# A two-block transformer step whose weights are laid out on the host as the kernel's chunks use them

## The chip, the cores and the metric

The kernel runs on one core of one Trainium2 chip. The metric is the device time of one execution in microseconds. A core has TensorE (PE, with its weight load PEld), VectorE (DVE), ScalarE (ACT), GpSimd (POOL) and SyncE (SP). SP and ACT issue transfers on hardware queues (q1 is SP's and q10 is ACT's in the profile), POOL on the software queue q0; all of them are carried out by the same 16 DMA engines.

## The reference, cut to what matters

Two blocks run one after the other on `x` (512 tokens, 1024 wide, float32). The first has an adaptive modulation, two kinds of attention and a mixture of 16 experts. The second has two layers, each with a mixer (convolution and latent attention; sparse attention) and a two-matrix MLP.

```python
mod = silu(c) @ ada_w + ada_b                        # 1024 -> 6 * 1024
h = rmsnorm(x, norm1_g) * (1.0 + scale1) + shift1
proj = h @ w_in                                      # 1024 -> 5128
merged = sigmoid(ga) * (o_fox @ w_branch_fox) + sigmoid(gb) * (o_sb @ w_branch_sb)
x = x + gate1 * (merged @ w_out)
h2 = rmsnorm(x, norm2_g) * (1.0 + scale2) + shift2
for e in range(16):                                  # top 1 group, top 2 experts of it
    act = silu(h2 @ w_gate[e]) * (h2 @ w_up[e])      # 1024 -> 512
    out = out + combine[:, e:e + 1] * (act @ w_down[e])
x = x + gate2 * out
for layer in range(2):
    x = x + rms_norm(mixer(rms_norm(x)), norm_mix_post[layer])
    x = x + rms_norm(relu(h @ mlp_w1[layer]) ** 2 @ mlp_w2[layer], norm_mlp_post[layer])
```

## The kernel before

All weights stay in HBM and are streamed once. A chunk is 4 k-tiles of 128 rows by 512 columns (`KK = 4`, `W = 512`), 1 MB, 8 KB in each of 128 partitions. `tall(w, k0, c0)` cuts it out of a weight matrix in its natural layout, and `load` and `halves` send it into one of the four slots of `RING`; SP waits (`chunk_begun`, or `low_ready` in the mixture) until the slot's last chunk has been used.

```python
def tall(w, k0, c0, kk=KK, width=W):
    return w[k0 * P:(k0 + kk) * P, c0:c0 + width].rearrange("(t p) n -> p t n", p=P)
```

So a partition's 8 KB come from four rows of the matrix, 2 KB from each. From a slot, ACT casts a half chunk to fp32r (line 970, in the mixture line 1186) and DVE takes the remainder (lines 2657 and 3051); PE multiplies high and low parts (line 1729).

**Start.** SP issues two 1 MB chunks of `ada_w`, then `x` (2 MB, line 556), a 2 MB pair of `ada_w` chunks (line 553), two more chunks, another pair (line 560), then the first chunks of `w_in`. ACT issues `c` and the identity (line 857), then eight groups of vectors, `c` again and two masks (line 860), 13 transfers in all; only then does it go on to its first instruction (line 881). When `x` is in, ACT and DVE make its norm (lines 1008, 1009, 2796, 2797), PE transposes the rows (line 1823), multiplies the second pair of `ada_w` chunks (line 1794), turns rows of modulation into columns (lines 1835, 1803), and the first projection begins (line 1729). POOL then issues eleven late loads (line 1530), five of them narrow strips of weights for `SW`.

**Mixture.** For each expert SP loads two gate chunks and two up chunks into `RING` (line 616) when the same chunk of the expert before has been split. `w_down` goes through ACT's queue into a buffer of its own, `DNW`, which holds one expert: ACT issues both halves (line 1217) as soon as the expert before has finished with the buffer, and PE reads the first half in the first eight matmuls of line 2246 and the second half in the next eight.

```python
def expert_down_weights(e, m):
    act.dma_start(DNW[:, :, m * W:(m + 1) * W], tall(a["expert_w_down"][0, e], 0, m * W)).then_inc(expert_down_in[m], 16)
```

`DNW` is `[128, 4, 1024]`, so a half is four runs of 2 KB in each partition. POOL stores an expert's result and loads the rows of a later one, 512 KB each, per expert. Experts beyond the 16 regular tiles ("spare") are loaded by SP in a loop that the routing decides on; no transfer of that loop is in the trace.

**After the mixture** the same ring serves the second block. SP also issues some fourteen small constants and the compression weights `CWS` (line 666), the latter in pieces of 256 bytes.

Of the kernel before, what the change touches and what calls it, by code (L numbers as in the profile page):

```python
# [29 lines left out]
P = 128  # L30
D = 1024
T = 512
NT = T // P
ND = D // P
W = 512
KK = 4
# [67 lines left out]

MLA0 = 0
AHEAD = 16

# [57 lines left out]
def program(nc, a, out):  # L165
# [210 lines left out]
    expert_down_in = loaded, loaded_rest  # L376
    DOWN_IN0 = 32, 16 * (len(VECS) + 2)
    HIT1 = PT[:, 0, :, :]
# [155 lines left out]
    with block as blk:  # L534

        @blk.sync
        def _(sp):
# [11 lines left out]
            ada = a["ada_w"][0]  # L549
# [13 lines left out]
            sp.dma_start(GATE1, a["ada_b"][:, 2 * D:3 * D]).then_inc(mod_io, 16)  # L563
            w_in = a["w_in"][0]
            w_cols = [0, 512, 1024, 1544, 2056, 2568]
            halves(CH["qkv"], w_in, w_cols[0])
# [30 lines left out]
            for half in range(2):  # L597
                n = CH["gates"] + 6 * half
                halves(n, w_in, 3080 + half * W)
                load(n + 2, tall(a["w_branch_fox"][0], 0, half * W))  # L600
# [6 lines left out]
                halves(n + 3, w_in, 4104 + half * W)  # L607
                load(n + 5, tall(a["w_branch_sb"][0], 0, half * W))
            for half in range(2):
                halves(CH["wout"] + 2 * half, a["w_out"][0], half * W)  # L610

            def expert(at_, w, e, k0, c0):

                n = CH["moe"] + at_
                sp.wait_ge(low_ready, part_no("wout", 2 * at_ + 2) if at_ < SLOTS else part_no("moe", 2 * (at_ - SLOTS) + 2))
                sp.dma_start(slot(n), tall(w[0, e], k0, c0)).then_inc(arrived[n % SLOTS], 16)

            for e in range(EXPERTS):
                for m in range(4):
                    expert(GU_AT[e] + m, a["expert_w_gate"] if m < 2 else a["expert_w_up"], e, KK * (m % 2), 0)  # L620
            for half in range(2):
                expert(LAST_DOWN + half, a["expert_w_down"], EXPERTS - 1, 0, half * W)

            sp.wait_ge(routed, 3)
            n_spare = sp.value_load(TAB[0:1, 7:8], min_val=0, max_val=SPARE)
            with sp.Fori(0, SPARE) as g:
                with sp.If(g < n_spare):
                    e = sp.value_load(TAB[0:1, bass.ds(g, 1)], min_val=0, max_val=EXPERTS - 1)

                    sp.wait_ge(down_done, (EXPERTS + g) * 2)  # L630
                    for m, (w, k0, c0) in enumerate([("expert_w_gate", 0, 0), ("expert_w_gate", KK, 0),
                                                     ("expert_w_up", 0, 0), ("expert_w_up", KK, 0),
                                                     ("expert_w_down", 0, 0), ("expert_w_down", 0, W)]):
                        src = a[w][0, bass.ds(e, 1), k0 * P:(k0 + KK) * P, c0:c0 + W]
                        sp.dma_start(SPW[:, m], src.rearrange("a (t p) n -> p (a t) n", p=P)).then_inc(spare_in, 16)
            aw = a["a_w_in_2"][0]
            for g in range(5):
                halves(CH["ain"] + 2 * g, aw, g * W)
            qup = a["a_w_q_up_2"][0]
            load(CH["qup"], tall(qup, 0, 0))  # L640
            load(CH["qup"] + 1, tall(qup, 4, 0, 2), 2)
            load(CH["qup"] + 2, tall(qup, 0, W, 6, 256), 6, 256)
            load(CH["kvup"], tall(a["a_w_kv_up_2"][0], 0, 0, 2, 1024), 2, 1024)
            for half in range(2):
                halves(CH["aout"] + 2 * half, a["a_w_out_2"][0], half * W)

            def mlp(layer):
                w1, w2 = a["mlp_w1_2"][layer], a["mlp_w2_2"][layer]
                with sp.Fori(0, 2) as i:
                    for g in range(4):  # L650
                        for h in range(2):
                            load(CH[f"up{layer}"] + 2 * g + h,
                                 w1[h * KK * P:(h + 1) * KK * P, bass.ds(i * (4 * W) + g * W, W)]
                                 .rearrange("(t p) n -> p t n", p=P), turn=i, per_turn=8)
                with sp.Fori(0, 2) as i:
                    for m in range(8):
                        load(CH[f"down{layer}"] + m, w2[m * KK * P:(m + 1) * KK * P, bass.ds(i * W, W)]
                             .rearrange("(t p) n -> p t n", p=P), turn=i, per_turn=8)

            mlp(0)  # L660
            cw = a["c_w_in_2"][0]
            halves(CH["cin"], cw, 0)
# [6 lines left out]
            for m, x in enumerate("kv"):  # L669
                src = a[f"c_cmp_w1_{x}_2"][0].rearrange("(l two) d e -> two d l e", two=2)  # L670
                later(CWS[0:DH, m], src[0])
                later(CWS[DH:P, m], src[1])
                later(PER[:, m, :], a[f"c_cmp_pe_{x}_2"][0])
                later(CW2[:, m, :], a[f"c_cmp_w2_{x}_2"][0])
# [6 lines left out]
            for g in range(2, 5):  # L681
                halves(CH["cin"] + 2 * g, cw, g * W)
            co = a["c_w_out_2"][0]
            halves(CH["cout"], co, 0)
# [37 lines left out]
        NORM_LOW = {name: ND * (n + 1) for n, name in enumerate(["qkv", "ain", "up0", "cin", "up1"])}  # L722
        NLATE = 11
        BCOL = VEC_AT["ada_b"]
# [122 lines left out]
        def _(act):  # L847
# [656 lines left out]
        def _(pool):  # L1504
            chain = [0]

            def link(ins):
# [8 lines left out]
            late_loads = [  # L1516
                (SW[:, :, SW_FA:SW_FA + 8], a["w_in"][0][:, 1536:1544].rearrange("(t p) n -> p t n", p=P)),
                (BF[:, :], a["b_forget"].rearrange("a b -> b a")),
                (LATERC[:, :], a["k_later_keys"]),
                (HALFC[:, :, :], a["k_halves"].rearrange("p (s n) -> p s n", s=2)),  # L1520
                (FLAGC[64:68, :], a["k_flags"]),
                (SW[:, :, SW_RG:SW_RG + 4], a["router_group_w"][0].rearrange("(t p) n -> p t n", p=P)),
                (SW[:, :, SW_RE:SW_RE + 16], a["router_expert_w"][0].rearrange("(t p) n -> p t n", p=P)),
                (SW[:, :, SW_GT:SW_GT + 48], a["c_w_in_2"][0][:, 2560:2608].rearrange("(t p) n -> p t n", p=P)),
                (COS[:, :, :], a["k_cos"].rearrange("p (a b) -> p a b", a=NT)),
                (SIN[:, :, :], a["k_sin"].rearrange("p (a b) -> p a b", a=NT)),
                (SW[:, :, SW_KR:SW_KR + 32], a["a_w_in_2"][0][:, 2560:2592].rearrange("(t p) n -> p t n", p=P))]
            pool.wait_ge(ada_dve, 2)
# [151 lines left out]
        def _(pe):  # L1680
# [144 lines left out]
            pe.wait_ge(n_ht[0], 5)  # L1825
            pe.wait_ge(loaded_rest, 16 * (len(VECS) + 2))
            pe.transpose(PB[6][:, 0:NVEC], VROWS, IDENT[0:NVEC, 0:NVEC]).then_inc(vec_t, 1)
# [1740 lines left out]

_INS = ["x", "c", "ada_w", "ada_b", "norm1_g", "w_in", "b_forget", "w_branch_fox", "w_branch_sb", "w_out", "norm2_g",  # L3570
        "router_group_w", "router_group_b", "router_expert_w", "router_expert_b", "expert_w_gate", "expert_w_up",
# [4 lines left out]

# [15 lines left out]
```

## Time and profile before

| | |
|---|---|
| three runs | 2218.11, 2220.15, 2220.37 us; median 2220.15 |
| profiled execution | span 2216.6 us from first to last instruction; the page has no other time of it |
| busy, share of the span | PE 96%, PEld 75%, DVE 55%, ACT 43%, POOL 8% |
| bytes moved | 309.05 MB in 153080 packets, nearly all of 2 KB |
| mean granted TensorE clock | 0.986 |

A wait of several engines ends at what the profile found to come last. A row of the stage view gives for each engine the busy time and the count of instructions in the stretch, then the granted clock, the mean share in which the 16 DMA engines were busy (it can pass 1 a little, as packets overlap) and what they moved. In a row of a queue stand its packets, megabytes and the time that its packets took, as a share of 16 engines over the stretch.

### The profile page before, as it was taken

The numbers are of one execution on the slowest core, as the hardware profiler recorded it, in microseconds if no ns is written. First come the engines' busy times: TensorE is split into PE (matmuls) and PEld (weight loads), VectorE is DVE, ScalarE is ACT, GpSimd is POOL, SyncE is SP. The second block draws the span as 40 slices with busy tenths as digits, with TensorE's granted clock in tenths as the row PEclk, the third lists the DMA queues.
The fourth block names the chain that finished last, engine by engine and source line by source line (L and its number), as shares of the span: only waits on it lengthen the run. The fifth ranks groups of instructions, "written<-read, shape, count | busy, mean of one in ns | idle before, by whom it ended". The sixth has DMA issues, their size and how long they took to land.

```text
span 2216.6 us, 25820 instructions
## 1 busy us (share of the span) xinstructions
PE 2132.4 (96%) x10108; PEld 1670.4 (75%) x10108; DVE 1211.2 (55%) x1702; ACT 953.0 (43%) x1484; POOL 188.3 (8%) x239
## 2 busy tenths in 40 slices
PE   8999999999999968999999999999999999999998
PEld 4768678867676647887878888878877767888887
DVE  6747654477777745367544454453446555445444
ACT  4455532346655524236431134343357765112343
POOL 2240001101000010000000000020223200000000
PEclk9999999999999988999999999999989999999999
DMA  9405035939999973220223322232100012332221
GB/s 350 162 25 177 9 127 176 364 133 354 383 379 373 383 270 99 91 79 27 77 90 104 101 95 95 95 106 95 60 1 3 3 50 86 98 102 94 102 99 58
DMA packets 153080, 309.05 MB, mean 139 GB/s; under 512 B 15062, under 2 KB 16619, under 8 KB 152957
## 3 DMA queue, kind: packets, MB, share of 16 engines
q1 hardware_dynamic: 122788, 229.98, 30.4%
q0 software_dynamic: 11648, 41.60, 4.9%
q10 hardware_dynamic: 18524, 35.81, 4.6%
q8 instruction: 81, 1.33, 0.2%
q14 instruction: 39, 0.32, 0.0%
HBM read 275.97 MB, written 30.99 MB: 138 GB/s over the span
## 4 chain that ended last, share of the span: by engine, by line
PE 84%; DVE 7%; DMA 4%; ACT 4%; issue 1%; POOL 0%; SPq 0%; ACTq 0%; DVEq 0%; POOLq 0%
PE PB L1729 60%; PE PB L2246 4%; PE PB L2514 3%; DMA BIG<-in_expert_w_down 3%; PE PB L2488 1%; PE PB L2438 1%; PE PB L2487 1%; PE PB L1881 1%; PE PB L1902 1%; PE PB L2004 1%; DVE WL L2657 1%; PE PB L2186 1%; PE PB L2521 1%; PE PB L2075 1%; DMA X<-in_x 1%
## 5 line engine op out<-in xcount | busy, mean ns | idle before, releaser
L2657 DVE TENSOR_TENSOR WL<-RING,WH 128x1024 fp32r<-128x1024 f32 x228 | 280.7, 1231 | 595.2 <-ACT WH L970 384.3
L970 ACT CAST WH<-RING 128x1024 fp32r<-128x1024 f32 x228 | 239.4, 1050 | 769.2 <-PE PB L1729 764.4
L1729 PE MATMUL PB<-HTH,WH 128*128 128x512 f32 x1056 | 412.2, 390 | 4.8 <-DVE HTL L2684 3.7
L1729 PE MATMUL PB<-HTL,WH 128*128 128x512 f32 x1056 | 411.0, 389 | 0.0
L1729 PE MATMUL PB<-HTH,WL 128*128 128x512 f32 x1056 | 410.9, 389 | 0.0
L1729 PEld LDWEIGHTS PB<-HTH,WH 128*128 128x128 f32 x1056 | 198.4, 188 | 48.1 <-issue 5.5
L1729 PEld LDWEIGHTS PB<-HTH,WL 128*128 128x128 f32 x1056 | 198.3, 188 | 41.5
L1729 PEld LDWEIGHTS PB<-HTL,WH 128*128 128x128 f32 x1056 | 198.4, 188 | 40.3
L1729 PE MATMUL PB<-WH,NHH 128*128 128x512 f32 x496 | 193.2, 390 | 1.8 <-DVE NHL L2662 1.8
L1729 PE MATMUL PB<-WL,NHH 128*128 128x512 f32 x496 | 193.0, 389 | 0.0
L1729 PE MATMUL PB<-WH,NHL 128*128 128x512 f32 x496 | 193.0, 389 | 0.0
L3051 DVE TENSOR_TENSOR EWL<-RING,EWH 128x1024 fp32r<-128x1024 f32 x128 | 151.8, 1218 | 50.3 <-ACT EWH L1186 49.9
L1186 ACT CAST EWH<-RING 128x1024 fp32r<-128x1024 f32 x128 | 130.7, 1049 | 86.6 <-PE PB L1729 71.6
L1729 PE MATMUL PB<-EWH,HTL 128*128 128x512 f32 x512 | 166.9, 407 | 0.0
L1729 PEld LDWEIGHTS PB<-EWH,HTL 128*128 128x128 f32 x512 | 93.9, 188 | 24.1 <-issue 6.7
L1729 PEld LDWEIGHTS PB<-WH,NHH 128*128 128x128 f32 x496 | 93.1, 188 | 21.7 <-DVE NHL L2662 2.6
L2246 PE MATMUL PB<-BIG,NAT 128*128 128x512 f32 x240 | 106.7, 594 | 2.4 <-DMA BIG<-in_expert_w_down 2.3
L1729 PEld LDWEIGHTS PB<-WH,NHL 128*128 128x128 f32 x496 | 93.1, 188 | 19.4
L1729 PEld LDWEIGHTS PB<-WL,NHH 128*128 128x128 f32 x496 | 93.1, 188 | 19.4
L1729 PE MATMUL PB<-WH,HTL 128*128 128x512 f32 (+1 forms) x296 | 99.6, 367 | 1.0 <-DVE BIG L3376 1.0
L1729 PE MATMUL PB<-EWL,HTL 128*128 128x512 f32 x256 | 100.3, 392 | 0.0
L2514 PE MATMUL PB<-PROB,NVA 128*128 128x512 f32 (+3 forms) x256 | 95.7, 456 | 1.7 <-ACT RST L1450 1.0
(594 smaller groups left out, 3453.5 us busy)
## 6 DMA issues: line engine op xcount, KB each, us to landing
RING<-in_mlp_w SPq DMA_DIRECT2D x64, 1024.0 KB, 5.1
RING<-in_expert_w_gate SPq DMA_DIRECT2D x32, 1024.0 KB, 7.8
RING<-in_expert_w_up SPq DMA_DIRECT2D x32, 1024.0 KB, 12.0
BIG<-in_expert_w_down ACTq DMA_DIRECT2D x30, 1024.0 KB
RING<-in_w_in SPq DMA_DIRECT2D x20, 1024.0 KB, 5.2
BIG<-in_ada_w SPq DMA_DIRECT2D x9, 2048.0 KB, 13.8
dispatch_rows<-BIG POOLq DMA_DIRECT2D x24, 512.0 KB, 18.6
RING<-in_a_w_in SPq DMA_DIRECT2D x10, 1024.0 KB, 5.1
```

Source lines behind the costliest of these rows:

```text
L970: ins = nc.scalar.copy(split_weights(stage, q)[0], halves_of(n, q))
L1186: nc.scalar.copy(EWH[:, q % MOE_SLOTS], halves_of(CH["moe"] + GU_AT[e] + j // 2, j)).then_inc(high_ready, 1)
L1729: yield pe.matmul(dst, lhs, rhs, start=(start and n == 0), stop=(stop_ and n == 2))
L1881: ins = pe.matmul(PB[u % 4][:, 0:nk + nk % 2], lhs, rhs, start=(n == 0), stop=(n == len(pairs) - 1))
L1902: ins = pe.matmul(PB[6 + u % 2][:, 0:DH], PT[0:n, u % 2, j, :], v(it, h, b, j, n), start=(j == 0), stop=(j == len(m) - 1))
L2004: ins = pe.matmul(PB[5 + h % 2][:, j * P:T], v, PROB[:, n % 4, 0:T - j * P], start=(j == 0), stop=(j == NT - 1))
L2075: ins = pe.matmul(PB[3 + 4 * (p % 2)][half, i * P:(i + 1) * P], SV[:, j, h * DH:(h + 1) * DH], SPT[:, u % 4, j, :], start=(j == 0), stop=( ...
L2186: ins = pe.matmul(PB[banks[d // 4]][:, (d % 4) * P:(d % 4 + 1) * P], NAT[:, i, d * P:(d + 1) * P], hits[:, i, :], start=(i == 0), stop=(i ...
L2246: ins = pe.matmul(PB[5 + m][:, :], ACTT[e % 2][:, k, :], w[:, k, :], start=(k == 0), stop=(k == KK - 1))
L2514: ins = pe.matmul(dst, lhs, rhs, start=(j == 0), stop=last)
L2657: return V.tensor_tensor(wl, halves_of(n, q), wh.bitcast(F32), ALU.subtract)
L3051: V.tensor_tensor(EWL[:, q % MOE_SLOTS], halves_of(CH["moe"] + GU_AT[e] + j // 2, j), EWH[:, q % MOE_SLOTS].bitcast(F32), ALU.subtract).th ...
```

## The change

The host writes each weight in the order of its chunks: for every chunk 128 rows of 8 KB, one for each partition. `tall` now picks a chunk by its number, and all chunk loads follow (`ada_w`, `w_in`, branches, `w_out`, experts, the second block). `x` is laid out as 128 rows of 16 KB. The eight groups of vectors and the second `c` become one array of 124 rows of 512 bytes (`vec_rows`), so ACT issues 5 transfers at the start. The five narrow strips become one array of 128 rows of 3456 bytes (`narrow_packed`), so POOL issues 7 late loads. `CWS` is laid out with 4 KB for each partition. The destinations in SBUF, the order of the loads, and all that is computed stay as they were.

```diff
     def tall(w, k0, c0, kk=KK, width=W):
-        return w[k0 * P:(k0 + kk) * P, c0:c0 + width].rearrange("(t p) n -> p t n", p=P)
+        return w[c0 // W, k0 // KK].rearrange("p (t n) -> p t n", t=kk)
...
-                sp.dma_start(ADA[i], ada[:, c0:c0 + W].rearrange("(t p) n -> p t n", p=P)).then_inc(ada_in[i], 16)
+                sp.dma_start(ADA[i].rearrange("p (m t) n -> p m (t n)", m=2),
+                             ada[c0 // W].rearrange("m p n -> p m n")).then_inc(ada_in[i], 16)
...
-            sp.dma_start(X[:, :, :], a["x"][0].rearrange("(i p) d -> p i d", p=P)).then_inc(aux_in, 16)
+            sp.dma_start(X[:, :, :], a["x_packed"].rearrange("p (i d) -> p i d", i=NT)).then_inc(aux_in, 16)
...
-                sp.dma_start(slot(n), tall(w[0, e], k0, c0)).then_inc(arrived[n % SLOTS], 16)
+                sp.dma_start(slot(n), tall(w[e], k0, c0)).then_inc(arrived[n % SLOTS], 16)
...
-            for name, rows in VECS[1:]:
-                src = a[name]
-                if len(src.shape) == 3:
-                    src = src.rearrange("a b c -> (a b) c")
-                rest(VROWS[VEC_AT[name]:VEC_AT[name] + rows, :], src.rearrange("a (r p) -> (a r) p", p=P))
-            rest(VROWS[0:8, :], a["c"].rearrange("a (r p) -> (a r) p", p=P))
+            rest(VROWS, a["vec_rows"])
             rest(TMPB, a["k_strict"])
...
-                act.dma_start(DNW[:, :, m * W:(m + 1) * W], tall(a["expert_w_down"][0, e], 0, m * W)).then_inc(expert_down_in[m], 16)
+                act.dma_start(DNW[:, :, m * W:(m + 1) * W], tall(a["expert_w_down_packed"][e], 0, m * W)).then_inc(expert_down_in[m], 16)
...
-                (SW[:, :, SW_FA:SW_FA + 8], a["w_in"][0][:, 1536:1544].rearrange("(t p) n -> p t n", p=P)),
+                (SW[:, :, :], a["narrow_packed"].rearrange("p (t n) -> p t n", t=ND)),
...
+def tile_rows(w, k0, c0, kk=KK, width=W):
+    return w[k0 * P:(k0 + kk) * P, c0:c0 + width].reshape(kk, P, width).transpose(1, 0, 2).reshape(P, kk * width)
+
+def blocks(w, cols):
+    return np.stack([np.stack([tile_rows(w, k0, c0) for k0 in range(0, w.shape[0] // P, KK)]) for c0 in cols])
```

## Rows read from the trace of the kernel before

**Rows 1.** The page: busy time of the engines over the span.

```profile
PE 2132.4 (96%) x10108; PEld 1670.4 (75%) x10108; DVE 1211.2 (55%) x1702; ACT 953.0 (43%) x1484; POOL 188.3 (8%) x239
```

**Rows 2.** Stages: three stretches, then clock, DMA share and GB/s.

```profile
0.00:75.00 75.00, 64.32 (x256) 41.14 (x257) 49.57 (x79) 33.31 (x51) 16.17 (x22) 0.93 0.99 349
...
525.00:800.00 275.00, 272.59 (x1078) 187.66 (x1077) 200.01 (x242) 156.60 (x201) 14.38 (x27) 1.00 1.02 374
...
1475.00:1600.00 125.00, 125.00 (x644) 104.06 (x644) 46.72 (x57) 43.58 (x61) 23.91 (x25) 1.00 0.33 99
```

**Rows 3.** Waits, whole run: who waited for whom: us in total, times, longest.

```profile
POOL NKA L1645 <- DMA HASC<-in_k_has: 10.4, 1, 10.4
...
PEld PB L2246 <- DMA BIG<-in_expert_w_down: 6.5, 6, 1.9
...
ACT BIG L1008 <- DMA X<-in_x: 5.4, 1, 5.4
```

**Rows 4.** Chain of waits at the start: start us, us, what.

```profile
2.04 12.95 DMA X<-in_x
...
21.70 6.21 PE PB L1823 x29
```

**Rows 5.** Chain of waits in the mixture.

```profile
527.79 6.87 PE PB L2246 x16
...
535.42 16.01 DMA BIG<-in_expert_w_down
...
567.49 6.87 PE PB L2246 x16
...
586.66 6.87 PE PB L2246 x16
...
761.46 6.87 PE PB L2246 x16
```

**Rows 6.** DMA, 15 to 38 us: SP's queue alone, rows of 2 KB.

```profile
q1 hardware_dynamic: 4455, 8.89, 105.2%
```

**Rows 7.** DMA, 9 to 14 us: mostly `x`, in rows of 4 KB.

```profile
q1 hardware_dynamic: 441, 1.81, 91.9%
q10 hardware_dynamic: 360, 0.15, 11.8%
```

**Rows 8.** DMA, 84 to 85.5 us: three rows of 16 KB among the packets.

```profile
DMA packets 36, 0.11 MB, mean 75 GB/s; under 512 B 2, under 2 KB 2, under 8 KB 33
```

**Rows 9.** DMA, 0 to 20 us: ACT's queue.

```profile
q10 hardware_dynamic: 664, 0.26, 5.1%
```

**Rows 10.** Timeline of the start: ACT's issue of the identity; PE's first batch.

```profile
1.69 0.37 ACTq L857 DMA_DIRECT2D IDENT<-in_k_ident  x1
...
8.21 9.83 PE L1794 MATMUL PB<-RING,STAT 128*1 128x512 f32 x16 [0.38 <-ACT STAT L881]
```

**Rows 11.** DMA, 2.2 to 5.6 us: the only queue in it.

```profile
q1 hardware_dynamic: 543, 1.09, 95.9%
```

**Rows 12.** DMA, 546 to 549 us: three queues at once.

```profile
q0 software_dynamic: 159, 0.57, 46.2%
q10 hardware_dynamic: 163, 0.33, 28.6%
q1 hardware_dynamic: 163, 0.33, 28.6%
```

**Rows 13.** Issues on ACT's, then on SP's queue in one expert of the mixture.

```profile
651.94 0.94 ACTq L1217 DMA_DIRECT2D BIG<-in_expert_w_down  x2
...
654.25 3.83 SPq L616 DMA_DIRECT2D RING<-in_expert_w_up  x2
```

**Rows 14.** DMA, 654 to 658 us.

```profile
q10 hardware_dynamic: 744, 1.49, 101.0%
q1 hardware_dynamic: 39, 0.06, 4.2%
```

**Rows 15.** The page's issues: KB each, median us from issue to landing.

```profile
RING<-in_mlp_w SPq DMA_DIRECT2D x64, 1024.0 KB, 5.1
```

More of the change, by code:

```diff
@@ L563, in _ @@
             sp.dma_start(GATE1, a["ada_b"][:, 2 * D:3 * D]).then_inc(mod_io, 16)
-            w_in = a["w_in"][0]
-            w_cols = [0, 512, 1024, 1544, 2056, 2568]
+            w_in = a["w_in_packed"]
+            w_cols = [m * W for m in range(6)]
             halves(CH["qkv"], w_in, w_cols[0])
@@ L598, in _ @@
                 n = CH["gates"] + 6 * half
-                halves(n, w_in, 3080 + half * W)
-                load(n + 2, tall(a["w_branch_fox"][0], 0, half * W))
+                halves(n, w_in, (6 + half) * W)
+                load(n + 2, tall(a["w_branch_fox_packed"], 0, half * W))
                 if half == 0:
@@ L606, in _ @@
                 pair(0, (10 + half) * W)
-                halves(n + 3, w_in, 4104 + half * W)
-                load(n + 5, tall(a["w_branch_sb"][0], 0, half * W))
+                halves(n + 3, w_in, (8 + half) * W)
+                load(n + 5, tall(a["w_branch_sb_packed"], 0, half * W))
             for half in range(2):
-                halves(CH["wout"] + 2 * half, a["w_out"][0], half * W)
+                halves(CH["wout"] + 2 * half, a["w_out_packed"], half * W)
             def expert(at_, w, e, k0, c0):
@@ L615, in expert @@
                 sp.wait_ge(low_ready, part_no("wout", 2 * at_ + 2) if at_ < SLOTS else part_no("moe", 2 * (at_ - SLOTS) + 2))
-                sp.dma_start(slot(n), tall(w[0, e], k0, c0)).then_inc(arrived[n % SLOTS], 16)
+                sp.dma_start(slot(n), tall(w[e], k0, c0)).then_inc(arrived[n % SLOTS], 16)
             for e in range(EXPERTS):
                 for m in range(4):
-                    expert(GU_AT[e] + m, a["expert_w_gate"] if m < 2 else a["expert_w_up"], e, KK * (m % 2), 0)
+                    expert(GU_AT[e] + m, a["expert_w_gate_packed"] if m < 2 else a["expert_w_up_packed"], e, KK * (m % 2), 0)
             for half in range(2):
-                expert(LAST_DOWN + half, a["expert_w_down"], EXPERTS - 1, 0, half * W)
+                expert(LAST_DOWN + half, a["expert_w_down_packed"], EXPERTS - 1, 0, half * W)
             sp.wait_ge(routed, 3)
@@ L633, in _ @@
                                                      ("expert_w_down", 0, 0), ("expert_w_down", 0, W)]):
[L634 to L636 removed]
+                        src = a[w + "_packed"][bass.ds(e, 1), c0 // W, k0 // KK]
+                        sp.dma_start(SPW[:, m].rearrange("p t n -> p (t n)"), src.rearrange("a p n -> p (a n)")).then_inc(spare_in, 16)
+            aw = a["a_w_in_packed"]
             for g in range(5):
                 halves(CH["ain"] + 2 * g, aw, g * W)
[L639 to L643, printed above, removed]
+            load(CH["qup"], a["q_up0"].rearrange("p (t n) -> p t n", t=4))
+            load(CH["qup"] + 1, a["q_up1"].rearrange("p (t n) -> p t n", t=2), 2)
+            load(CH["qup"] + 2, a["q_up2"].rearrange("p (t n) -> p t n", t=6), 6, 256)
+            load(CH["kvup"], a["kv_up"].rearrange("p (t n) -> p t n", t=2), 2, 1024)
             for half in range(2):
[L645 removed]
+                halves(CH["aout"] + 2 * half, a["a_w_out_packed"], half * W)
             def mlp(layer):
[L648 removed]
+                w1, w2 = a["mlp_w1_packed"][layer], a["mlp_w2_packed"][layer]
                 with sp.Fori(0, 2) as i:
@@ L669, in _ @@
             for m, x in enumerate("kv"):
-                src = a[f"c_cmp_w1_{x}_2"][0].rearrange("(l two) d e -> two d l e", two=2)
-                later(CWS[0:DH, m], src[0])
-                later(CWS[DH:P, m], src[1])
+                src = a["cmp_w1_packed"][m].rearrange("p (l e) -> p l e", e=DH)
+                later(CWS[0:DH, m], src[0:DH])
+                later(CWS[DH:P, m], src[DH:P])
                 later(PER[:, m, :], a[f"c_cmp_pe_{x}_2"][0])
@@ L3567, in _, with columns, laid_out @@
             sp.wait_ge(stored, 16 * NT)
+def tile_rows(w, k0, c0, kk=KK, width=W):
+    return w[k0 * P:(k0 + kk) * P, c0:c0 + width].reshape(kk, P, width).transpose(1, 0, 2).reshape(P, kk * width)
+def blocks(w, cols):
+    return np.stack([np.stack([tile_rows(w, k0, c0) for k0 in range(0, w.shape[0] // P, KK)]) for c0 in cols])
+def columns(w):
+    return range(0, w.shape[1], W)
+def laid_out(g):
+    w_in, aw, cw = g["w_in"][0], g["a_w_in_2"][0], g["c_w_in_2"][0]
+    qup, kvup = g["a_w_q_up_2"][0], g["a_w_kv_up_2"][0]
+    by_columns = lambda w: blocks(w, columns(w))
+    narrow = np.concatenate([w_in[:, 1536:1544], aw[:, 2560:2592], cw[:, 2560:2608], g["router_group_w"][0],
+                             g["router_expert_w"][0]], axis=1)
+    assert narrow.shape[1] == SW_N
+    return {
+        "x_packed": g["x"][0].reshape(NT, P, D).transpose(1, 0, 2).reshape(P, NT * D),
+        "c": g["c"],
+        "vec_rows": np.concatenate([g[name].reshape(rows, P) for name, rows in VECS]),
+        "ada_packed": by_columns(g["ada_w"][0]),
+        "w_in_packed": blocks(w_in, (0, 512, 1024, 1544, 2056, 2568, 3080, 3592, 4104, 4616)),
+        "w_branch_fox_packed": by_columns(g["w_branch_fox"][0]),
+        "w_branch_sb_packed": by_columns(g["w_branch_sb"][0]),
+        "w_out_packed": by_columns(g["w_out"][0]),
+        "narrow_packed": narrow.reshape(ND, P, SW_N).transpose(1, 0, 2).reshape(P, ND * SW_N),
+        "expert_w_gate_packed": np.stack([by_columns(w) for w in g["expert_w_gate"][0]]),
+        "expert_w_up_packed": np.stack([by_columns(w) for w in g["expert_w_up"][0]]),
+        "expert_w_down_packed": np.stack([by_columns(w) for w in g["expert_w_down"][0]]),
+        "a_w_in_packed": blocks(aw, range(0, 2560, W)),
+        "q_up0": tile_rows(qup, 0, 0), "q_up1": tile_rows(qup, 4, 0, 2), "q_up2": tile_rows(qup, 0, W, 6, 256),
+        "kv_up": tile_rows(kvup, 0, 0, 2, 1024),
+        "a_w_out_packed": by_columns(g["a_w_out_2"][0]),
+        "mlp_w1_packed": np.stack([by_columns(w) for w in g["mlp_w1_2"]]),
+        "mlp_w2_packed": np.stack([by_columns(w) for w in g["mlp_w2_2"]]),
+        "c_w_in_packed": blocks(cw, range(0, 2560, W)),
+        "c_w_out_packed": by_columns(g["c_w_out_2"][0]),
+        "cmp_w1_packed": np.stack([g[f"c_cmp_w1_{x}_2"][0].reshape(CMP_LEN // 2, 2, DH, DH).transpose(1, 2, 0, 3)
+                                   .reshape(P, CMP_LEN // 2 * DH) for x in "kv"]),
+    }
@@ L3583 @@
     arrays, aps = {}, {}
-    given = {name: np.ascontiguousarray(inputs[name]) for name in _INS}
+    given = {name: np.asarray(inputs[name]) for name in _INS}
+    given = {**{name: given[name] for name in _PLAIN}, **laid_out(given)}
     given.update(constants())
     for name, v in given.items():
+        v = np.ascontiguousarray(v)
         arrays[f"in_{name}"] = v
```

28 lines of the change are left out of this document (13 added, 15 removed).

## The prediction

> **What bounds the kernel now.** I read the page first. PE is busy in 96% of the span [rows 1], so a faster transfer pays only where PE, or what feeds it, stands still for a transfer. Then the stages: for 0 to 75 us and for 525 to 800 us the 16 DMA engines are busy all the time (share 0.99 and 1.02), elsewhere far less, as 0.33 in 1475 to 1600 us, where PE works 125.00 of 125 us [rows 2]. The waits name three users of transfers that this change touches: ACT for `x`, PE's weight load for `w_down`, POOL for a constant [rows 3]. The chain of waits, last, tells which of them reach the end: `x` (12.95 us after its issue) at the start [rows 4], and `w_down` in the mixture, in four pieces of 15.0 to 16.0 us of which one is shown [rows 5]. POOL's wait is not in the chain, and after the mixture no transfer of weights is in it.
>
> How much is in the mixture: from 567.49 to 586.66 an undisturbed expert takes 19.17 us; from 527.79 to 761.46 twelve of them take 233.67 [rows 5]. 12 x 19.17 is 230.0, so the transfers cost some 3.6 us there. That is the whole of it: below 19.17 us an expert is bound by PE (272.59 of 275 us busy [rows 2]).
>
> **What a packet costs.** A chunk moves in 2 KB packets: 8.89 MB in 23 us is 387 GB/s, or 84.7 ns for 2 KB on one of 16 engines [rows 6]. The 4 KB packets of `x` share their stretch with small ones of q10: q1 has 91.9 of 103.7 parts of the time, so 1.81 MB in 4.43 us, 409 GB/s, 160 ns for 4 KB [rows 7]. A fixed part and a part by size through these two give 9 ns and 37.8 ns per KB: an 8 KB packet is estimated at 311 ns against 339 for four of 2 KB (8% less), a 16 KB packet at 613 against 641 for four of 4 KB. The bounds: 339 and 641 (no gain with size), and 302 and 604 (no fixed part left at all). I take 311, as the fixed part is what the two sizes show. That a partition's 8 KB really go as one packet follows from three packets above 8 KB, where both ends of a row are contiguous for 16 KB [rows 8]; the slots of `RING` and `x` are so after the change. `DNW` is not: a half is still four runs of 2 KB, so ACT's `w_down` stays at 2 KB packets.
>
> The Trainium skill, "DMA: Bandwidth & Descriptors", section "Where 436 GB/s comes from", says that for loads from HBM the HBM side binds, at about 358 GB/s for a core, and not the DMA engines; by it the size of a packet changes nothing here. The rows stand above that figure, at 387 and 409 [rows 6, 7], so it does not bind this single core. That loads stay at today's rate is a rival all the same, below.
>
> **The start, part by part.** Ahead of the end of `x` on SP's queue stand two chunks and `x` itself. Chunks: 16 packets of 8 KB per engine, 27.5 ns less each: 0.44 us. `x`: 8 of 16 KB, 28 ns less each: 0.22 us. ACT's small loads: 664 packets took 5.1% of 20 us, 1.0 us of each engine, some 41 packets on each [rows 9]; queues take turns packet by packet (159, 163 and 163 in the same 3 us, whether of 4 or 2 KB [rows 12]), so with only 24 of SP's packets before the end of `x`, at most 24 of the 41 come in between and 0.4 us moves behind it. Sum: 1.1 us; bounds 0 (packets no better, the small ones as before) and 1.6 (no fixed part: 0.6 and 0.3, and 0.7 of the small ones).
>
> From `x` on everything is a chain of computing up to the first projection and beyond [rows 4], so 1.1 us goes through if nothing else is late. Next after it would be PE's first batch on `ada_w`, 8.21 to 18.04 [rows 10], which the identity releases. So it costs nothing either way; without that cover, 1.8 us. The second pair of `ada_w` has some 10 MB ahead of it and gains twice what `x` gains.
>
> **Joined small loads.** `vec_rows` replaces nine transfers by one of 124 rows. ACT comes to its first instruction earlier, but waits there for the identity: nothing. The vectors are read by PE after line 1823, at 27.9 [rows 4]. A small packet took 26 ns [rows 7]; if all rows went through one engine, 124 turns of 311 + 26 ns would make 42 us and cost some 15 us. I assume four engines, as 124 divides by four and not by sixteen: 31 turns, 10.4 us, nothing late. The narrow strips end in one row of 3456 bytes for each partition; POOL's issue is off the chain, and its cover is the first projection. `CWS`: POOL's wait of 10.4 us shrinks [rows 3]; that is the most it could bring, but PE is full in that stage [rows 2], so I take nothing, and nothing there gets later.
>
> **The mixture.** The DMA share is 1.02 [rows 2]; four of each expert's chunks of six get 8% faster, so the engines have about 5% to spare and `w_down` lands earlier. The 3.6 us of stalls go, what is late next is PE itself. I take 3.5; bounds 0 and 3.6 on the gain's side, the other side is the second rival.
>
> **After the mixture** a chunk lands 5.1 us after issue [rows 15] and nothing on the chain waits for it: 0. Its cover is the other three slots of the ring. No spare expert ran in this trace.
>
> Sum: 1.1 + 3.5 = 4.6 us. On the profiled span 2216.6 becomes 2212.0. The median of the runs stands 3.55 us above that span, and I keep this distance: 2220.15 - 4.6 = 2215.5 us.
>
> **Rivals.**
>
> *Loads are no faster.* HBM or the engines give 390 GB/s at any packet size. For it: the small difference between 387 and 409, and the latter is reckoned out of a mixed stretch. Against it: 4 KB already does better. The start then gains only the 0.4 us of small packets, and the mixture, still full, half of its stalls by fewer descriptors: 2220.15 - 0.4 - 1.8 = 2218.0. That the packets stay at 2 KB in spite of the new layout ends at the same figure; the three long packets speak against it [rows 8].
>
> *`w_down` starves (slower).* Turns go by packet, not by bytes [rows 12]: SP's packets become four times as long and ACT's stay, so whenever both wait, ACT's share falls from a half to a fifth. `w_down` is the transfer with least room: its second half is issued at 535.42 and read at 527.79 + 19.17 + 3.43 = 550.39, 14.97 us later [rows 5]. It needs, per engine, its own 64 packets (both halves, 5.4 us), POOL's 16 of 4 KB (2.6), SP's two up chunks (16 x 311 ns = 5.0), and 2.4 us from issue to the first packet and from the last to landing (5.1 less 2.7 for 1 MB [rows 6, 15]): 15.4 us from the first half's issue, 15.0 from the second's. That is level. The mechanism decides from the point where packets of a gate chunk are ahead too: with three of its eight, 0.9 us an expert, 12.6 us over 14, against 4.6 gained: 2220.15 + 8.0 = 2228.2. 
>
> The Trainium skill names the turn-taking too ("DMA: Bandwidth & Descriptors", section "Queues, rings and completion order": each engine goes round the queues that have work, a packet at a time). The trace agrees with 159, 163 and 163 packets [rows 12]; of the order in which descriptors are made it says nothing that decides this.
>
> *More is gained.* The earlier identity and the free queue of SP let the first batch and the first chunks run ahead, and POOL's earlier constants help at their places: 2 to 3 us more, 2213.
>
> **Chances.** My forecast 0.55, loads no faster 0.18, starving 0.15, more gained 0.12. What a measurement of this kernel can tell from no change is 0.2%, 4.4 us, so the line is at 2215.7 and the forecast sits on it: of its 0.55, 0.34 is faster and 0.21 the same. Loads no faster: the same. Starving: 0.13 slower, 0.02 the same. More gained: faster. In sum 0.46 faster, 0.41 the same, 0.13 slower. The forecast's own range is 2213.5 to 2218. The range of 8 in 10 goes from 2212.0 (the upper bounds of both gains, 5.2, and some of the last case) to 2226.0 (most of the starving case).
>
> **What would show it.** Packets of 8 KB and more on q1, and in 15 to 38 us above 415 GB/s. `x` lands at about 14.0 in place of 15.0, and the last 29 transposes of line 1823 begin at 20.6 in place of 21.7. In the mixture no piece of `w_down` in the chain, and 230 us from the first to the thirteenth block of line 2246. Wrong would be: q1 still at 387 GB/s (first rival), waits of line 2246 for `w_down` that grow (second), or a change of some us after 850 us, where I expect none.

## The result, and the profile after

The changed kernel takes 2270.39 us (median), the kernel before on the same chip 2219.41: a ratio of 1.0208, 95% interval 1.0187 to 1.0228. It is 2.1% slower; the forecast was 2215.5 and the range ended at 2226.0. Of its four runs, all in the median, one took 4305.85 us, for a reason that isn't known, and stands outside the ratio; the others took 2271.47, 2269.30 and 2256.59. The profiled execution's span is 2269.9 us, 53.3 more than before; the traces below account for these 53.3.

The page has the same matmuls in 16 us more of busy time [rows 1], and the layout did what it says: 66720 packets in place of 153080. First the page, then the stages of [rows 2], then the waits of [rows 3], all of the changed kernel; the last line is PE's own wait in the kernel before:

```profile
PE 2148.8 (95%) x10108; PEld 1674.9 (74%) x10108; DVE 1211.6 (53%) x1702; ACT 951.5 (42%) x1484; POOL 183.6 (8%) x235
...
DMA packets 66720, 309.05 MB, mean 136 GB/s; under 512 B 10814, under 2 KB 11587, under 8 KB 39333
```
```profile
0.00:75.00 75.00, 60.59 (x244) 36.30 (x245) 47.57 (x77) 29.91 (x49) 11.54 (x18) 0.93 0.87 345
525.00:800.00 275.00, 245.28 (x920) 164.11 (x919) 173.40 (x208) 133.54 (x170) 12.81 (x24) 0.94 0.84 322
```
```profile
PEld PB L2237 <- DMA BIG<-in_expert_w_down_packed: 42.0, 13, 7.4
PE PB L2237 <- DMA BIG<-in_expert_w_down_packed: 31.9, 7, 6.6
POOL HT L1582 <- DMA dispatch_rows<-NAT,IDX: 12.6, 1, 12.6
...
POOL NKA L1636 <- DMA HASC<-in_k_has: 8.8, 1, 8.8
```
```profile
PE PB L2246 <- DMA BIG<-in_expert_w_down: 2.3, 3, 1.1
```

In the mixture PE works 245 of 275 us where it worked 273, and the DMA share *fell* from 1.02 to 0.84: over the whole stage the engines have time to spare. PE waits for `w_down` 31.9 us in seven pieces, its weight load 42.0; before it was 2.3 and 6.5 [rows 3]. Line 2237 is 2246 of before, 1720 is 1729, 1785 is 1794, 1814 is 1823.

One stalled expert in the chain of waits (start us, us, what), and PE's clock in it. Behind the busy times of the engines stand the granted clock, the DMA share and GB/s; the first two windows show the instructions of line 2237 alone, the third, the end of the wait, all five engines.

```profile
535.64 6.87 PE PB L2237 x16
...
554.76 6.87 PE PB L2237 x16
...
562.56 20.18 DMA BIG<-in_expert_w_down_packed
...
582.79 5.52 PE PB L2237 x8
```
```profile
554.76:561.63 6.87, 6.87 (x16) 2.69 (x15) 1.00 0.93 346
```
```profile
582.79:588.31 5.52, 5.52 (x8) 2.15 (x8) 0.66 0.09 37
```
```profile
577.00:582.50 5.50, 0.33 (x1) 0.00 (x0) 1.89 (x3) 0.00 (x0) 0.00 (x0) 0.74 1.01 420
```

A half of `w_down` that took 16.01 us from issue to landing [rows 5] takes 20.18. And the stall costs twice: eight matmuls that take half of 6.87, 3.43 us, take 5.52 behind it, at a granted clock of 0.66, between its two levels of 1.2 and 2.4 GHz. While PE waits, the DMA engines are full (1.01); they rest behind the wait, beside the eight matmuls (0.09). ACT, whose casts empty the slots, waits 11.88 us for PE (576.75 to 588.63), and SP issues no chunk between 577.5 and 590.97.

The transfers say why. SP's, POOL's and ACT's queues, first while all three have work, then over the whole wait:

```profile
q1 hardware_dynamic: 129, 0.93, 54.9%
q0 software_dynamic: 128, 0.49, 29.7%
q10 hardware_dynamic: 129, 0.26, 16.7%
```
```profile
q1 hardware_dynamic: 665, 4.83, 56.7%
q10 hardware_dynamic: 1056, 2.10, 29.9%
q0 software_dynamic: 288, 1.05, 12.4%
```

These are 571 to 575 us and 562 to 582.74 us. As before [rows 12] each queue gets the same number of turns (a few packets of 4 bytes among them), but a turn of SP's now lasts nearly four times as long: 129 packets of ACT in 4 us are 32 per us, against 163 in 3, 54 per us. The ratio is 1.7; the turns by their packets are 310 + 158 + 84 = 552 ns against 84 + 158 + 84 = 326, also 1.7 (4 us of 16 engines are 64 us; 0.49 MB of POOL's are 120 packets in 29.7% of them, 158 ns each; 0.93 MB of SP's give 310, 0.26 MB of ACT's 84).

The start, as in [rows 4, 7 and 10]: PE's timeline (start, us, what, in brackets the idle time before it and who ended it), then the chain:

```profile
20.68 3.38 PE L1814 MATMUL PB<-IDENT,BIG 128*128 128x128 f32 x29 [1.04 <-DVE BIG L2788]
27.37 0.44 PE L1818 MATMUL PB<-IDENT,BIG 124*128 124x124 f32 x1 [3.30 <-DMA BIG<-in_k_caus]
```
```profile
3.35 23.88 DMA BIG<-in_k_caus
...
27.81 9.82 PE PB L1785 x16
```

The transposes of `x` begin 1.02 us earlier, as forecast, and end 3.9 us earlier. Then PE waits 3.30 us for ACT's last small load, a mask that lands at 27.2, and the next batch runs slowly (9.82 us). The first projection begins at 43.69, before at 40.98.

**Where the 53.3 us are.** The first mixture block (the sixteen matmuls of line 2237 for one expert) begins 7.85 us later (535.64 against 527.79 [rows 5]): 2.7 from the start, 5.1 from the mixture's first rows, the tokens' rows that POOL stores and fetches for the experts (PE waits 3.60 us for them and then runs slowly, 1.97 us for a step of 0.87). From the first to the fifteenth expert's block 316.4 us pass (535.64 to 852.00; before 527.79 to 799.81, 272.0): 44.3. Behind it 1.1 is left. The changed kernel's chain, the chain before, and PE's timeline at the first rows:

```profile
852.00 3.43 PE PB L2237 x8
```
```profile
799.81 3.43 PE PB L2246 x8
```
```profile
529.16 1.97 PE L2185 MATMUL PB<-IDENT,HT 128*128 128x128 f32 x8 [3.60 <-DMA HT<-dispatch_rows]
```

### The profile page after: what moved, and what is told of

The parts are those of the page before. It is cut to its first block, busy times and chain, and to the rows that moved or that the text cites. A ratio compares the mean times of both kernels' runs of the same rounds, so it can differ in the third digit from the quotient of the medians.

```text
span 2269.9 us, 25808 instructions
## 1 busy us (share of the span) xinstructions
PE 2148.8 (95%) x10108; PEld 1674.9 (74%) x10108; DVE 1211.6 (53%) x1702; ACT 951.5 (42%) x1484; POOL 183.6 (8%) x235
## 2 busy tenths in 40 slices
DMA packets 66720, 309.05 MB, mean 136 GB/s; under 512 B 10814, under 2 KB 11587, under 8 KB 39333
## 4 chain that ended last, share of the span: by engine, by line
PE 80%; DMA 8%; DVE 7%; ACT 3%; issue 1%; POOL 0%; ACTq 0%; DVEq 0%; POOLq 0%
PE PB L1720 57%; DMA BIG<-in_expert_w_down_packed 6%; PE PB L2237 5%; PE PB L2505 3%; DMA BIG<-in_k_caus 1%; PE PB L2479 1%; PE PB L2429 1%; PE PB L2478 1%; PE PB L1872 1%; PE PB L1893 1%; PE PB L1995 1%; PE PB L2066 1%; DVE WL L2648 1%; PE PB L2512 1%; DMA dispatch_rows<-NAT,IDX 1%
## 5 line engine op out<-in xcount | busy, mean ns | idle before, releaser
L2237 PE MATMUL PB<-BIG,NAT 128*128 128x512 f32 x240 | 121.9, 658 | 31.9 <-DMA BIG<-in_expert_w_down_packed 31.9
L2237 PEld LDWEIGHTS PB<-BIG,NAT 128*128 128x128 f32 x240 | 49.3, 210 | 95.1 <-issue 51.9
```

Of the source, the lines that this page charges most:

```text
L2237: ins = pe.matmul(PB[5 + m][:, :], ACTT[e % 2][:, k, :], w[:, k, :], start=(k == 0), stop=(k == KK - 1))
```

## The experiments

The theory after the result: queues take turns by packet, so a queue with 2 KB packets is held back by one with 8 KB beside it, and `w_down` has no room for that. Rivals: the new order of `w_down`'s own source makes it slow; the clock fell for its own reasons; any mix of long and short packets is bad. Times are medians in us, ratios are to the kernel before on the same chip, with 95% intervals.

| | us | ratio | |
|---|---|---|---|
| the change | 2270.4 | 1.0208 | 1.0187 to 1.0228 |
| e1 gate, up back to 2 KB | 2222.2 | 1.0012 | 1.0002 to 1.0022 |
| e2 `w_down` to 8 KB | 2219.2 | 1.0003 | 0.9990 to 1.0016 |
| e3 128 rows of vectors | 2258.3 | 1.0172 | 1.0155 to 1.0189 |
| e4 before, gate and up at 8 KB | 2263.3 | 1.0200 | 1.0183 to 1.0217 |
| e6 gate, up at 4 KB | 2232.2 | 1.0058 | 1.0035 to 1.0080 |
| e7 e2 and e3 | 2213.9 | 0.9978 | 0.9968 to 0.9988 |
| e8 before, the start changed | 2218.3 | 0.9990 | 0.9980 to 1.0000 |
| e9 before, vectors joined | 2220.9 | 1.0003 | 0.9994 to 1.0012 |
| e10 e7, gate and up at 4 KB | 2211.9 | 0.9963 | 0.9949 to 0.9977 |
| e11 e7, gate and up at 2 KB | 2209.3 | 0.9954 | 0.9937 to 0.9970 |
| e12 before, `w_down` at 8 KB | 2214.0 | 0.9977 | 0.9968 to 0.9986 |

**e1: gate and up chunks back in natural rows.**

```diff
-                sp.dma_start(slot(n), tall(w[e], k0, c0)).then_inc(arrived[n % SLOTS], 16)
+                src = tall(w[e], k0, c0) if n >= CH["moe"] + LAST_DOWN else w[0, e, k0 * P:(k0 + KK) * P, :].rearrange("(t p) n -> p t n", p=P)
+                sp.dma_start(slot(n), src).then_inc(arrived[n % SLOTS], 16)
...
```

> The changed kernel with one part undone: the gate and up chunks of the sixteen experts come from the weights' natural rows again, so SP's packets in the mixture have 2 KB; everything else stays as changed, ACT's w_down too. Theory 1 (turns by packet: each 2 KB packet of w_down waits for an 8 KB packet of SP, 311 ns, and for a 4 KB one of POOL, 159 ns): SP's packets are short again, PE's 31.9 us of waits for w_down go down to about 5, the mixture takes about 272 us in place of 316, and the run comes to about 2223 us (2270.4 less 44 and less some 3 for the first rows). Theory 2 (w_down's own new source order makes its transfer slow; in 565 to 567 us its packets came one every 97 ns on an engine in place of 85 though nothing else ran): no change, about 2270 us. Theory 3 (the granted clock is what fell, and the transfers only look late): no change either.

2222.2: nearly the whole loss goes with the form of SP's chunks, though `w_down`'s source keeps its new order. The second theory falls. So does the clock as a cause of its own: the mean granted clock, 0.986 before and 0.977 in the changed kernel, is 0.985 here. The weight load's wait for `w_down` is back at 6.4 us. POOL's wait at the first rows, 12.6 us in the changed kernel, is 8.5:

```profile
POOL HT L1583 <- DMA dispatch_rows<-NAT,IDX: 8.5, 1, 8.5
...
PEld PB L2238 <- DMA BIG<-in_expert_w_down_packed: 6.4, 6, 3.4
```

**e2: the buffer of `w_down` laid out by halves**, so both sides of a half have 8 KB in a row.

```diff
-    DNW = big(12288, KK, D)
+    DNW = big(12288, 2, KK, W)
...
-                act.dma_start(DNW[:, :, m * W:(m + 1) * W], tall(a["expert_w_down_packed"][e], 0, m * W)).then_inc(expert_down_in[m], 16)
+                act.dma_start(DNW[:, m], tall(a["expert_w_down_packed"][e], 0, m * W)).then_inc(expert_down_in[m], 16)
...
```

> The changed kernel with the buffer of w_down laid out by halves, so that a half of w_down is one run of 8 KB in each partition on both sides; the same bytes, the same queues and the same order. Theory 1 (turns by packet): w_down's packets are as long as SP's, its share of a three-way turn goes from 2 of 14 KB to 8 of 20 KB, the waits for it go, the mixture takes 268 to 273 us, and the run comes to 2219 to 2226 us; POOL's 4 KB packets stay squeezed, so the 3.6 us for the first rows ahead of the mixture stay. Theory 2 (w_down's source order): its source rows would be read as they lie, so this one too would recover; this run does not tell 1 from 2, the natural rows of gate and up do. Theory 3 (clock): no change, 2270 us.

2219.2, by the medians 51 us less than the changed kernel. In its chain the blocks stand 19.13 us apart without a piece of `w_down`, and ACT's packets now carry as much as SP's. POOL's wait stays, at 12.3 us, as 4 KB packets still stand beside 8 KB.

```profile
591.83 6.87 PE PB L2237 x16
...
610.96 6.87 PE PB L2237 x16
...
764.02 6.87 PE PB L2237 x16
```

**e3: four rows of zeros behind the 124.**

```diff
-        "vec_rows": np.concatenate([g[name].reshape(rows, P) for name, rows in VECS]),
+        "vec_rows": np.concatenate([g[name].reshape(rows, P) for name, rows in VECS] + [np.zeros((P - NVEC, P), np.float32)]),
...
```

> The changed kernel with four rows of zeros added to the joined vectors, 128 rows in place of 124, nothing else. Theory 1 (124 rows go to four engines, 31 each, and the two masks stand behind them on these four engines, one small packet for each long packet of SP): with 128 rows over sixteen engines each engine has 8 + 8 + 8 + 8 small packets; the last mask lands before 15 us in place of 27.2, PE's gap of 3.3 us before the transpose of the vectors goes, and with it the slower batch behind it (9.82 us in place of 6.96): 6.3 us less, about 2264 us. Rival (ACT's queue as a whole is squeezed by SP's long packets, however its rows are spread): the mask still lands after 24 us and the time stays within 1 us of 2270.

2258.3: 12 us less by the medians, but 8 by the ratios (1.0208 and 1.0172) and by the profiled spans (2269.9 and 2261.9), where 6.3 were expected; with runs of 2254 to 2263 us it can't be told closer. In the trace the start accounts for 7 (first projection at 36.74 in place of 43.69) and the first rows for 3.5 (first block at 525.18, 10.5 earlier); the rest of the run gives 2.5 back. PE no longer waits for the vectors, and its batch has its 7.03 us:

```profile
20.52 3.38 PE L1814 MATMUL PB<-IDENT,BIG 128*128 128x128 f32 x29 [1.04 <-DVE BIG L2788]
23.74 0.27 PE L1818 MATMUL PB<-IDENT,BIG 124*128 124x124 f32 x1
23.94 7.03 PE L1785 MATMUL PB<-RING,STAT 128*1 128x512 f32 x16
```

How many engines took the rows is read from SP's packets and ACT's side by side. The changed kernel from 17 to 26 us, then e3 from 14 to 18:

```profile
q1 hardware_dynamic: 493, 3.61, 99.3%
q10 hardware_dynamic: 113, 0.05, 2.4%
```
```profile
q1 hardware_dynamic: 191, 1.56, 94.0%
q10 hardware_dynamic: 192, 0.09, 8.2%
```

One small packet goes with each long one where both have work: 192 to 191 is all engines, 113 to 493 is about four of sixteen. The Trainium skill says the same ("DMA: Bandwidth & Descriptors", section "Why a DMA increments its semaphore by 16 and not by 1": a transfer uses the largest number of engines up to 16 that divides its rows), which for 124 is four. In one thing the expectation missed: the masks don't land before 15 us but at about 19.

**e4: the kernel before, gate and up alone in 8 KB rows.**

```diff
-                sp.dma_start(slot(n), tall(w[0, e], k0, c0)).then_inc(arrived[n % SLOTS], 16)
+                src = w[e, 0, k0 // KK].rearrange("p (t n) -> p t n", t=KK) if n < CH["moe"] + LAST_DOWN else tall(w[0, e], k0, c0)
+                sp.dma_start(slot(n), src).then_inc(arrived[n % SLOTS], 16)
...
```

> The kernel before with one part of the change: only the gate and up chunks of the experts are laid out in 8 KB rows. Theory 1 (turns by packet): this part alone brings nearly the whole loss: waits of PE for w_down of some 32 us, the mixture at about 316 us, the first rows some 3 us late: 2219.4 + 44 + 3, about 2267 us. Theory 2 (w_down's own source order): w_down is in its natural order here, so no loss: about 2219 us. Theory 3 (clock): nothing to say on which part, the loss should need the other parts too, some figure between.

2263.3. One part of the change brings the loss, with `w_down` in its natural order and the start as before. PE's waits are nearly those of the changed kernel:

```profile
PE PB L2247 <- DMA BIG<-in_expert_w_down: 30.5, 6, 5.7
```

**e6: gate and up in two runs of 4 KB.**

```diff
-                sp.dma_start(slot(n), tall(w[e], k0, c0)).then_inc(arrived[n % SLOTS], 16)
...
+                    sp.dma_start(slot(n).rearrange("p (m t) n -> p m (t n)", m=2),
+                                 w[e, k0 // 2:k0 // 2 + 2].rearrange("m p n -> p m n")).then_inc(arrived[n % SLOTS], 16)
...
```

> The changed kernel with the gate and up chunks of the experts in 4 KB packets (two runs of 4 KB in each partition), between the 2 KB of e1 (2222 us) and the 8 KB of the change (2270 us); w_down stays at 2 KB. Theory 1 (turns by packet): beside SP and POOL a packet of w_down comes every 84 + 159 + 159 = 402 ns on an engine, in place of 327 with 2 KB and 552 with 8 KB, so the second half of w_down lands about a third of the way from e1's to the changed kernel's; waits for it of 5 to 15 us, PE's clock falls in some, 2228 to 2245 us. If instead it were a step (any packet longer than w_down's own brings the whole loss): about 2268; if the price began only at 8 KB: 2222.

2232.2, neither 2222 nor 2268: the price goes with the length of the packet beside. PE's wait is between the two as well:

```profile
PE PB L2241 <- DMA BIG<-in_expert_w_down_packed: 11.7, 7, 2.7
```

The slow matmuls behind the waits nearly go: behind six of the seven the half block, the eight matmuls that waited, takes 3.70 us (5.40 behind the seventh, of 2.42 us). In the changed kernel it takes 5.40 to 6.68 behind six of seven. The longest wait here, then the longest there (PE's timelines):

```profile
591.94 3.70 PE L2241 MATMUL PB<-BIG,NAT 128*128 128x512 f32 x8 [2.70 <-DMA BIG<-in_expert_w_down_packed]
```
```profile
693.80 6.34 PE L2237 MATMUL PB<-BIG,NAT 128*128 128x512 f32 x8 [6.61 <-DMA BIG<-in_expert_w_down_packed]
```

**e7: both repairs, e2 and e3** (their two edits together).

> The changed kernel with both repairs: w_down in halves of 8 KB a partition (e2) and 128 rows of vectors (e3). If the two are separate, as theory 1 has it, the start gains 5.7 us on e2 (PE 2.4 us behind the kernel before at 40 us in e2, 3.3 ahead in e3), the mixture keeps e2's 19.13 us an expert: 2219.2 - 5.7 = 2213.5 us, and 2210 if the first rows of the mixture, late by 2.7 us in e2 and on time in e3, are on time too. If the repairs share one cause: 2219.

2213.9, a ratio of 0.9978: faster than before. By the ratios e2 takes off 0.0205 and e3 0.0036, which would leave 0.9967; with intervals 0.002 to 0.004 wide the two gains add up as far as can be told.

**e8: the kernel before with the start changed** (`x` in 16 KB rows, `ada_w` in 8 KB rows, 128 rows of vectors).

```diff
-            ada = a["ada_w"][0]
+            ada = a["ada_packed"]
...
-            sp.dma_start(X[:, :, :], a["x"][0].rearrange("(i p) d -> p i d", p=P)).then_inc(aux_in, 16)
+            sp.dma_start(X[:, :, :], a["x_packed"].rearrange("p (i d) -> p i d", i=NT)).then_inc(aux_in, 16)
...
```

> The kernel before with the start alone changed: x in 16 KB rows, ada_w in 8 KB rows, vectors joined in 128 rows; all other loads as before. Theory 1: x lands 1.0 us earlier, and PE stands still for less between its first batch and the transposes of x, so its clock holds and the 29 transposes take 3.4 us in place of 6.2: 1.0 + 2.6 us, PE is 3.3 to 3.6 us ahead at 40 us, 2219.6 - 3.5 = 2216 us. Rival (the clock at the transposes is chance, or goes with another load): 1 us, 2218.6.

1.8 us less; the interval takes in both nothing and the 3.5, so the trace decides. The rival of 1 us falls. The 29 transposes take 3.38 or 3.39 us in the profiles of all nine kernels that load `x` and `ada_w` in long rows, and 4.80 to 6.21 in the four that don't (before, e4, e9, e12), so it isn't chance; nor is it the joined vectors, which e9 has. Here the first projection begins at 37.48 (40.98 before), the first mixture block at 524.02 (527.79 [rows 5]), 3.77 us ahead; but `w_down` of the next expert, issued 3.8 us earlier, lands only 0.7 us earlier (550.76; 551.43 before):

```profile
524.02 6.87 PE PB L2244 x16
...
531.65 19.11 DMA BIG<-in_expert_w_down
...
550.80 1.55 PE PB L2244 x3
```

The DMA engines are full there (share 0.98 in 525 to 550 us), so most of the lead is waited away.

**e9: the kernel before with the nine vector loads joined to 124 rows** (the change's own edit).

> The kernel before with the nine loads of vectors joined to one of 124 rows, all else as before, so SP's packets have 2 and 4 KB. Theory 1 (124 rows on four engines, one small packet a turn): 55 small packets on each of these four, a turn of 85 + 27 ns, or 165 + 29 beside x: about 8 us, the last mask lands before 15 us, PE doesn't wait for the vectors, 2219.6 us (no change). Rival (124 rows on few engines are late whatever stands beside them): the mask lands after 24 us, PE waits before the transpose of the vectors, 2222 us or more.

2220.9, no change. After 16 us ACT's queue moves nothing: beside packets of 2 and 4 KB the rows on four engines are in time. It is the long packets beside them that make them late.

**e10 and e11: e7 with gate and up in 4 KB, then in 2 KB packets** (the edits of e6 and e1).

> The kernel of e7 with the gate and up chunks in 4 KB packets: w_down then has the longest packets in the mixture (8 KB), and POOL's 4 KB rows ahead of the mixture stand beside packets of their own length. Theory 1 (turns by packet): POOL's wait for the stored rows was 11.9 us in e7 (8 KB beside it), 9.7 in e6 (4 KB), 8.5 in e1 (2 KB); here about 9.7 again, the first rows 2 to 3 us earlier, no stall for w_down, an expert at 19.13 us: 2213.9 - 2.5 = 2211.5 us. Rival (the wait for the stored rows is of the order of the transfers and not of their packets, or gate and up come too late when their packets are shorter than w_down's): 2214 us or more.

> The kernel of e7 with the gate and up chunks in 2 KB packets, the mirror of the changed kernel: now SP's packets are short beside 8 KB ones of ACT. Theory 1 (turns by packet, and the loser pays only while the other queue has work): w_down has 2 MB for each expert against SP's 4 MB, 16 turns of 309 + 84 + 159 ns or 8.8 us, after which SP has the engines to itself; gate and up have slots in advance, so ACT waits for up by some us in sum, as in e1 and e8 (13 to 15 us, off PE's path), PE doesn't stall, about 2213 to 2217 us. Rival (any mix of short and long packets costs what the changed kernel lost, whoever has the short ones): 2230 us or more.

2211.9 as expected, and 2209.3, which is below what was expected: e11 is the fastest version, 0.46% under the kernel before (interval 0.30 to 0.63%). POOL's wait at the first rows follows SP's packets again, 9.6 and 8.9 us after 11.9 in e7. In e11 the packets are as unequal as in the changed kernel, with the long ones on ACT's side, and nothing is lost: ACT waits 14.9 us for up chunks, which have slots ahead, and PE never does. So "any mix is bad" falls; what counts is that the transfer without room is not on the queue with the short packets.

```profile
ACT EWH L1182 <- DMA RING<-in_expert_w_up: 14.9, 13, 1.8
...
POOL HT L1583 <- DMA dispatch_rows<-NAT,IDX: 8.9, 1, 8.9
```

e10 and e11 can't be told apart by their intervals.

**e12: the kernel before with `w_down` alone at 8 KB** (the edit of e2, and the packed source for it).

> The kernel before with one thing changed: w_down in halves of 8 KB a partition on both sides; gate, up and everything else in 2 KB packets as before. If the prediction's mixture term was right in kind (3.6 us of waits for w_down that a faster w_down removes), the waits go, an expert takes 19.13 us and the run is 3 to 4 us shorter, 2217 us beside 2220.5. If those waits come from the filled engines whatever the packets, or go over to gate and up, which now stand behind 8 KB packets: no change.

2214.0, 5.4 us under the kernel before (3.1 to 7.1 by the interval): blocks 19.13 us apart from the first on, no wait of line 2246 for a transfer, and 4.2 us less from the first to the fifteenth block. This one edit brings about what the whole prediction promised, 4.6 us.

```profile
526.93 6.87 PE PB L2246 x16
546.06 6.87 PE PB L2246 x16
565.20 6.87 PE PB L2246 x16
```

## Why the prediction was wrong

**The mixture: the step that failed.** "The DMA share is 1.02; four of each expert's chunks of six get 8% faster, so the engines have about 5% to spare and `w_down` lands earlier." Faster engines don't help a transfer whose turns get longer. The rival *`w_down` starves* had the mechanism and was given 0.15; the argument against it and its price both fail in the runs.

- "`w_down` goes first because its descriptors are made first, and this order stays." The order covers only the first part. In the 6 us from 562 the changed kernel moves 571 of ACT's packets, in those from 652 the kernel before moves 750 (both counts with a few of 4 bytes), of some 1024; the rest goes turn by turn. I read one window of 4 us [rows 14] and took it for the whole transfer.
- The rival's price. It had 19 packets of SP on each engine ahead of `w_down`'s last (two up chunks, 16, and "three of its eight" of a gate chunk). 4.83 MB in 562 to 582.74 us are 590 packets of 8 KB, 37 on each engine: the end of the last gate chunks, both up chunks, and nearly all of the next expert's gate chunks, since SP refills its queue while `w_down` still waits. 18 more by 311 ns are 5.6 us, with the rival's 0.9 an estimate of 6.5; the stall was 5.46. Over the mixture the rival's 0.9 us an expert was 44.3 / 14 = 3.2, with the term that follows.
- Not in the sum at all: PE's clock behind the stalls. The seven half blocks behind them take 5.52, 5.40, 3.70, 6.34, 5.40, 6.32 and 6.68 us, 39.4 in all, where seven times 3.43 are 24.0; only the one behind the shortest stall (0.55 us) is hardly slower. That is 15 us on top of 31.9 of waits, 47 in all, and less the 3.6 that was lost there before about the 44.3.

The "3.6 us of stalls" were right in kind: e12 takes them out and gains 5.4. The change put the long packets on the wrong side.

**The start.** The 1.1 us for `x` came out (1.02). The price of a long packet did so only beside other queues (310 ns above). With SP's queue nearly alone, 9.29 MB in 15 to 38 us are 404 GB/s (387 in [rows 6]), 4% more, where 415 was to be passed: 1134 packets of 8 KB in 23 us of 16 engines are 324 ns each, a gain of 15 ns on four of 2 KB where 28 was reckoned. With 15 the sum of 1.1 would have been 0.9, and 1.02 doesn't tell the two apart. Two other terms were mis-sized.

```profile
q1 hardware_dynamic: 1248, 9.29, 99.5%
```

- "31 turns, 10.4 us, nothing late." Four engines was right. But the same four carry 8 packets of the identity and 16 of the two masks, which stand in the same queue and the same wait: 55 turns, eight of them beside the 16 KB packets of `x`. 47 at 338 ns and 8 at 640 are 21 us. The identity, first of them, is in at 9.3, so its 8 turns began at about 6.6; 21 us on is 27.6, and the mask landed at 27.2. It cost 3.3 us of wait and the clock of the batch behind.
- The transposes of `x` took 6.21 us [rows 4] and now take 3.38. Before, PE's first batch ended at 18.04 [rows 10] and the 29 transposes began 3.66 us later; the granted clock (behind PEld's to POOL's busy times, then DMA share and GB/s) was 0.53 beside them. Now the batch ends at 18.46 and they begin 2.2 us later, at 1.00. The kernel before, then the changed one:

```profile
21.70:27.90 6.20, 6.20 (x30) 6.08 (x30) 5.60 (x8) 4.08 (x7) 0.00 (x0) 0.53 1.05 387
```
```profile
20.70:24.00 3.30, 3.30 (x29) 3.13 (x29) 3.16 (x5) 2.95 (x7) 0.00 (x0) 1.00 1.00 405
```

  So the start is worth 3.5 us (e8) to 4.2 (e3) at the first projection, more than three times the forecast. That the shorter pause of PE is what keeps the clock up is argued: the pause and the clock change together in these profiles, and no run changed the pause alone. In [rows 4] the 29 transposes take 214 ns each, and I didn't ask why.

**The first rows of the mixture** weren't in the sum. POOL's 4 KB packets stand beside SP's first chunks there. POOL's wait is 9.1 us before, 12.6 after, 9.7 with 4 KB (e6) and 8.5 with 2 KB (e1) beside it. Over all runs it is 10.6 to 12.6 us beside 8 KB, 9.6 and 9.7 beside 4 KB and 8.5 to 9.3 beside 2 KB. It is the same mechanism at a second place, though in e3, where PE waits only 0.26 us for the rows, the 10.6 us delayed almost nothing.

**After the mixture** the forecast of nothing holds (1.1 us).

## What to carry to other kernels

Before one transfer's packets are made longer, look at who shares the engines with it: queues take turns by packet, so the change gives bandwidth away from every queue whose packets stay short, and the transfer with the least room should have the longest ones. Reckon the delay with all that the other queue can issue until the landing, not only with what is in flight, and add the slow clock behind a long stall (5.4 to 6.7 us here for eight matmuls that take 3.43; behind most of e6's short stalls there was none). A joined load of 124 rows ran on four engines; beside long packets it was late, and so was what stood behind it in its queue. Four rows of zeros put that right and cost nothing that could be seen.

## What the runs showed of the hardware

- A packet's price is nearly its bytes: 310 ns for 8 KB against 4 times 84 with three queues at work. Long packets on one queue brought 4% (404 GB/s against 387).
- A stall of 5.46 us costs another 2.1 in the eight matmuls behind it (granted clock 0.66).
- A lead of 3.77 us into a stage filled by transfers came out as 0.7 (e8). With `w_down` at 8 KB the stage has room: in e10 the first block begins 3.9 us ahead of the kernel before (523.90), the fifteenth 7.5 (792.33).
